# The last half of a decoder layer rebuilt from the output products on, with the embedding gate formed by plain fp32 products

## The edit

The head norm uses the statistics instruction for each head and a square root of ScalarE with a reciprocal. The output projection gives its result turned (128 x 128 products, weights as the stationary side), starts its banks with the residual by a product with the identity, and so gives the turned residual stream from which the high and low parts of the normed tokens are read at once; the natural form is made later by transposes. The roots move from GpSimd to ScalarE, the splits are done in halves by ScalarE and VectorE alone, and the embedding product moves into the mixing steps. The gate takes unsplit weights and unsplit tokens in plain fp32, in two halves of the contraction. The loads of the output weights, the embedding weights and the first unit get places and times of their own. The diff, cut to its core:

```diff
-             [[], [], [("y_values",)]],
-             [[], [], []]]
+             [[], [("ple", 0)], [("y_values",)]],
+             [[], [("ple", 1)], []]]
...
-    return steps + [("out_sgu", 0), ("Ra", own), ("out_more", 0), ("Rb", own), ("y_state",), ("y",), ("out_sgu", 1), ("out_more", 1),
-                    ("y_turn",), ("out_rwkv",)]
+    return steps + [("out_own",), ("Ra", own), ("out_sgu", 0, 0), ("Rb", own), ("y_state",), ("y",), ("out_sgu", 0, 2),
+                    ("out_sgu", 1, 0), ("out_sgu", 1, 2), *[("y_turn", k) for k in range(4)], ("out_rwkv",)]
...
-    SPLIT_TAIL = [i for i, (what, _) in enumerate(TAIL_UNITS) if what not in ("w_out", "w_ple")]
-    TAIL = [("turn", "ffn2")]
-    for j in range(NG + 1):
-        TAIL += [("up", j, 0)] if j < NG else []
-        TAIL += [("turn_hid", j - 1)] if j >= 1 else []
-        TAIL += [("up", j, 1)] if j < NG else []
-        TAIL += [("down", j - 1)] if j >= 1 else []
-    TAIL += [("turn", "ple"), ("gate", 0), ("gate", 1), ("final",)]
-
-    ahead, n = [], 0
...
+    LAST_USE = {n: n - HIGH_SLOTS for n in range(HIGH_SLOTS, len(UNITS))}
...
+    TAIL = [*splits("w1", 1), ("up", 0, 0), ("mean", 0), ("silu", 0), ("up", 0, 1), ("hidden", 0),
+            *splits("w3", 1), ("up", 1, 0), ("silu", 1), ("turn_hid", 0), *splits("w2", 0), ("up", 1, 1), ("hidden", 1),
+            ("turn_nat",), *splits("w1", 2), ("down", 0, 0), ("down", 0, 1)]
+    for j in range(2, NG):
+        TAIL += [*splits("w3", j), ("up", j, 0), ("silu", j), ("turn_hid", j - 1), *splits("w2", j - 1),
+                 ("up", j, 1)]
+        if j < LAST:
+            TAIL += [("hidden", j), *splits("w1", j + 1), ("down", j - 1, 0), ("down", j - 1, 1)]
+    TAIL += [*splits("w2", LAST), ("hidden", LAST), ("down_part", LAST - 1, 0, 0), ("turn_hid", LAST),
+             ("down_part", LAST - 1, 0, 2), ("down", LAST, 0), ("add", 0), ("down", LAST - 1, 1), ("turn", 0),
+             ("down", LAST, 1), ("add", 1), ("gate", 0, 0), ("turn", 1), ("gate", 1, 0), ("mean", 1),
+             ("gate", 0, 1), ("gate", 1, 1), ("gated", 0), ("gated", 1), ("final",)]
...
+        out_units = [nc.alloc_sbuf_tensor_at(f"out_unit{n}", [P, KD, NB], F32, offset=aH_at + n * slot_size) for n in range(2)]
+        w_ple = nc.alloc_sbuf_tensor_at("w_ple", [P, KP, D], F32, offset=wH_at)
+        ple_own = nc.alloc_sbuf_tensor_at("ple_own", [P, D], F32, offset=sq_at)
...
+            def load_out(n):
+                if n == 0:
+                    bank_done(sp, (("AB", PER_HALF - 1), 0))
+                else:
+                    bank_done(sp, (("X64a", OWN), 1))
+                    bank_done(sp, (("AB", OWN - 1), 0))
+                sp.dma_start(out_units[n][:], io["w_out"].rearrange("(k p) c -> p k c", p=P)[:, :, half(n)]).then_inc(out_ready[n], 16)
+
+            def load_ple():
+
+                bank_done(sp, (("AB", PER_HALF - 1), 0))
+                sp.dma_start(w_ple[:], io["w_ple"].rearrange("(k p) c -> p k c", p=P)).then_inc(ple_ready, 16)
...
+            def load_tail(n):
...
+                if n == 0:
+                    bank_done(sp, (("S", PER_HALF - 1), 0))
+                elif n == 1:
+                    bank_done(sp, (("X32b", OWN), 0))
...
+                elif n == 2:
                     for q in range(2):
...
+                elif n < 5:
                     for q in range(2):
...
+                elif n == 5:
+                    bank_done(sp, (("out",), 1))
                 else:
-                    unit_used(sp, i - RING)
-                place = place_of(i)[0]
...
-            def split_low(n):
-                loaded(pool, SPLIT_TAIL[n])
-                pool.wait_ge(t["high"], n + 1)
-                make_low(pool, n, slice(low_from(n), unit_size(SPLIT_TAIL[n]))).then_inc(t["low_pool"], 1)
...
-            def root(i):
-                pool.wait_ge(t["mean"], i + 1)
...
-                pool.tensor_tensor(own_rstd[:], own_ss[:], neg_half[:], ALU.pow).then_inc(t["rstd"], 1)
...
-            def keep():
...
+            def keep_residual():
+
+                for q in range(2):
+                    to = claim((("out",), q))
+                    for i in range(4):
+                        mm(to[:, i * C:(i + 1) * C], ident[:], h_turned[:, 4 * q + i, :], i == 0, False)
...
+            def out_part(n, i, k, last=False):
+                return mm(bank_of((("out",), n))[:, i * C:(i + 1) * C], out_units[n][:, k, i * P:(i + 1) * P], y_out[:, k, :],
+                          False, last)
+
+            def out_sgu(n, first):
                 pe.wait_ge(m["sgu"], 1)
-                out_product(n, KR, KR + 2, True, False)
-
...
+            def ple(n):
+                to = claim((("ple", n), 0))
+                pe.wait_ge(ple_ready, 16)
+                pe.wait_ge(p_ready, 16)
+                for k in range(KP):
+                    done = mm(to, p_own[:, k, :], w_ple[:, k, half(n)], k == 0, k == KP - 1)
+                done.then_inc(full((("ple", n), 0)), 1)
...
+            def turn_y(k):
+                key = (("y_turn", k), 0)
+                to = claim(key)
+                pe.wait_ge(m["y_fin"], 2 * k + 2)
+                pe.transpose(to[:, 0:P], yc[:, k * P:(k + 1) * P], ident[:]).then_inc(full(key), 1)
...
+                for k in range(2):
+                    bank_read(pe, (("y_turn", k), 0))
+                    for n in range(2):
+                        for i in range(4):
+                            out_part(n, i, k)
+                for k in range(2, KR):
+                    bank_read(pe, (("y_turn", k), 0))
                 for n in range(2):
-                    out_product(n, 0, KR, False, True)
-
...
+                    for i in range(4):
+                        out_part(n, i, 2)
+                        done = out_part(n, i, 3, i == 3)
+                    done.then_inc(full((("out",), n)), 1)
...
+            def mean_own():
...
+                for k in range(KD):
+                    done = mm(to[:, 0:1], h_sq[:, k * P:(k + 1) * P], inv_width[:], k == 0, k == KD - 1)
...
+            def gate(n, part):
+                key = (("gate", n, 0), 0)
+                to = claim(key) if part == 0 else bank_of(key)
+                unit = UNIT_AT["w_ple_gate", n]
+                unit_loaded(pe, unit)
+                for k in range(4 * part, 4 * part + 4):
+                    pe.wait_ge(t["n_high"], KD + k + 1)
+                    done = mm(to, n_ple[:, k, :], unit_shape(unit, slots[unit % RING])[:, k, :], k == 0, k == KD - 1)
+                if part == 1:
+                    done.then_inc(full(key), 1)
...
+                copy(h_turned[:], hT[:, :, T - C:T], m["own_kept"])
...
+            def root_y():
+                act.wait_ge(m["y_stats"], 2 * G)
+                act.activation(y_rms[:], y_mv[:, :, 1], ACT.Sqrt, bias=gn_eps[:]).then_inc(m["y_rms"], 1)
...
+            def place_high(key, name, q):
+                src = take(key)
+                for k in range(4 * q, 4 * q + 4):
+                    act.activation((nH if name == "ffn2" else n_ple)[:, k, :], src[:, (k - 4 * q) * P:(k - 4 * q + 1) * P], ACT.Copy,
+                                   scale=vec("norm_" + name, k)).then_inc(t["n_high"], 1)
...
+            def place_out():
                 for q in range(2):
-                    key = (("turn", name), q)
-                    src = take(key)
-                    if name == "ple" and q == 0:
+                    place_high((("out",), q), "ffn2", q)
+                for q in range(2):
+                    act.wait_ge(t["n_ready"], 4 * q + 4)
+                    key = (("out",), q)
+                    act.activation(h_turned[:, 4 * q:4 * q + 4, :], bank_of(key).rearrange("p (k c) -> p k c", c=C),
+                                   ACT.Copy).then_inc(drained(key), 1)
+                    act.wait_ge(drained(key), nth(key))
...
+            def split_high(n, part):
...
+                    unit_used(act, LAST_USE[n])
+                unit_loaded(act, n)
+                at = unit_part(n, part)
+                act.activation(high_of(n)[:, at], slots[n % RING][:, at], ACT.Copy).then_inc(t["high"], 1)
...
+            def mean(i):
...
+                act.activation(own_rms[:, i:i + 1], src, ACT.Sqrt, bias=eps[:], scale=scale).then_inc(t["rms"], 1)
...
+                act.activation(own_rms[:, 2:3], own_ss[:, 1:2], ACT.Sqrt, bias=rms_eps[:], scale=1.0 / D).then_inc(t["rms"], 1)
...
+                slots_of = [(e, k) for e in range(2) for k in range(KR)]
+                for n, (e, k) in enumerate(slots_of):
+                    if k == 0:
+                        take((("y",), e))
+                    dve.bn_stats(y_stats[:, 2 * k + e, :], bank_of((("y",), e))[:, k * HD:(k + 1) * HD]).then_inc(m["y_stats"], 1)
+                    if k == KR - 1:
+                        dve.wait_ge(m["y_stats"], e * G + KR)
+                        for i in range(KR):
```

(154 more changed lines are left out.)

488 lines of the change are left out of this document (213 added, 275 removed).

## What the kernel has to compute

```python
h = x + 0.5 * swiglu(rms_norm(x, norm_ffn1), ffn1_w1, ffn1_w3, ffn1_w2)
z = rms_norm(h, norm_mix) @ w_in
y_rwkv = rwkv7_group(z[..., :RWKV_COLS], ...)      # recurrence, then for each head of 64:
#   y = layer_norm(y, gn_g, gn_b, 64e-5); y = y + sum(r*k*r_k) * v; y = y * g
y_sgu = chunked_sgu_group(z[..., RWKV_COLS:], ...) # 512 columns of a gated MLP
h = h + concatenate([y_rwkv, y_sgu]) @ w_out                     # 1024 x 1024
h = h + 0.5 * swiglu(rms_norm(h, norm_ffn2), ffn2_w1, ffn2_w3, ffn2_w2)
gate = sigmoid(rms_norm(h, norm_ple) @ w_ple_gate)               # 1024 x 1024
h = h + gate * (p @ w_ple)                                       # 256 x 1024
out = rms_norm(h, norm_final)
# swiglu(x, w1, w3, w2) = (silu(x @ w1) * (x @ w3)) @ w2
```

## The kernel as it stood

| quantity | value |
|---|---|
| time, median of 3 runs | 1238.68 us (1238.17 to 1266.4) |
| profiled execution, span of the slowest core (core 7) | 1236.5 us |
| spans of the eight cores | 1221.7 to 1236.5 us |
| busy in the span: PE, DVE, ACT, POOL | 93%, 58%, 32%, 17% |
| mean granted clock, core 7 and core 1 | 0.945, 0.965 |
| moved by DMA | 132.79 MB |

### Profiler output for the unedited kernel

One profiled execution on the slowest core, in us unless ns is written; L12 is line 12 of the kernel. 1 busy time (PEld: TensorE's weight loads), 2 busy tenths in 40 slices (PEclk: granted clock), 3 DMA queues, 4 the chain that ended last, 5 costly groups with the idle time before them and its releaser, 6 DMA issues. The chain is left out here.

```text
span 1236.5 us, 15322 instructions; the slowest of 8 cores (1221.7 to 1236.5 us)
## 1 busy us (share of the span) xinstructions
PE 1150.3 (93%) x6136; PEld 939.6 (76%) x6136; DVE 714.8 (58%) x890; ACT 401.4 (32%) x475; POOL 215.7 (17%) x117
## 2 busy tenths in 40 slices
PE   2698999999999998999999999999899999689986
PEld 1476888888888886888888876677799998368874
DVE  4887666666766765242332527278768625467554
ACT  4333232321323212121212434233422342255643
POOL 1000000000000000000000234125403002359852
PEclk9888999999999998999999999999799999788877
DMA  7012222223212217521412111100255323989850
GB/s 216 17 52 69 97 75 68 86 85 136 84 66 84 75 69 253 178 100 47 153 51 73 52 64 41 34 1 35 43 146 157 77 47 115 336 252 297 259 187 17
DMA packets 70312, 132.79 MB, mean 107 GB/s; under 512 B 29017, under 2 KB 33113, under 8 KB 67554
## 3 DMA queue, kind: packets, MB, share of 16 engines
q1 hardware_dynamic: 67760, 124.40, 31.6%
q10 hardware_dynamic: 2482, 7.41, 1.9%
HBM read 116.59 MB, written 15.20 MB: 107 GB/s over the span
## 5 line engine op out<-in xcount | busy, mean ns | idle before, releaser
L1114 PE MATMUL psum<-b_high,up_high 128*128 128x512 f32 x616 | 243.2, 395 | 24.9 <-DVE b_low L2026 11.4
L1115 PE MATMUL psum<-b_low,up_high 128*128 128x512 f32 x616 | 242.3, 393 | 0.0
L1116 PE MATMUL psum<-b_high,up_low 128*128 128x512 f32 x616 | 242.2, 393 | 0.0
L1114 PEld LDWEIGHTS psum<-b_high,up_high 128*128 128x128 f32 x616 | 117.5, 191 | 51.5 <-issue 22.1
L1114 PE MATMUL psum<-unit_high,down_high 128*128 128x512 f32 x352 | 138.3, 393 | 5.1 <-DVE down_low L2102 5.1
L1115 PE MATMUL psum<-unit_low,down_high 128*128 128x512 f32 x352 | 137.9, 392 | 0.0
L1116 PE MATMUL psum<-unit_high,down_low 128*128 128x512 f32 x352 | 137.9, 392 | 0.0
L1116 PEld LDWEIGHTS psum<-b_high,up_low 128*128 128x128 f32 x616 | 117.2, 190 | 24.6
L1115 PEld LDWEIGHTS psum<-b_low,up_high 128*128 128x128 f32 x616 | 117.3, 190 | 24.5 <-issue 0.2
L1617 ACT ACTIVATE up_high<-up_full 128x1024 fp32r<-128x1024 f32 (+1 forms) x66 | 76.8, 1194 | 174.3 <-DVE up_full L2061 138.8
L961 POOL COPY h_own<-state_space 128x512 f32<-128x512 f32 x1 | 0.7, 672 | 656.1 <-ACT state_space L1690 656.1
(11 more groups left out here) (291 smaller groups left out, 1909.5 us busy)
## 6 DMA issues: line engine op xcount, KB each, us to landing
slot<-in_ffn_w SPq DMA_DIRECT2D x15, 2048.0 KB, 12.0
up_full<-in_ffn_up SPq DMA_DIRECT2D x44, 512.0 KB, 3.8
unit_full<-hid_scr SPq DMA_DIRECT2D x11, 1024.0 KB, 5.9
hid_scr<-stage SPq DMA_DIRECT2D x10, 1024.0 KB, 3.9
down_full<-in_ffn_w SPq DMA_DIRECT2D x16, 512.0 KB, 3.6
raw<-in_w_in ACTq DMA_DIRECT2D x13, 512.0 KB, 3.8
raw<-in_w_in SPq DMA_DIRECT2D x9, 512.0 KB, 3.4
xs<-in_xT SPq DMA_DIRECT2D x8, 512.0 KB, 13.7
```

Of the source, the lines that this page charges most:

```text
L1114: pe.matmul(acc, weights_high, high, start=first, stop=False)
L1115: pe.matmul(acc, weights_high, low, start=False, stop=False)
L1116: return pe.matmul(acc, weights_low, high, start=False, stop=last)
```

## On the chip

Change in run time: -1.0%.

| | before | after |
|---|---|---|
| time, median of 20 runs each, taken side by side | 1242.0 us (from 1237.42) | 1236.17 us (from 1222.12) |
| ratio after / before | | 0.9899, interval 0.9867 to 0.9931 |
| profiled execution, its own time | | 1224.78 us |
| its spans, eight cores | 1221.7 to 1236.5 us | 1212.5 to 1223.0 us |
| PE, DVE, ACT, POOL busy | 93, 58, 32, 17% | 94, 58, 33, 9% |

The change made the kernel 1.0% faster, 12 to 14 us. The ratio is taken from the runs in which no die was slowed, while the medians in the table hold the slowed runs too. The prediction had 36.5 us and a range that ends at 1217 us.

The account below looks back on a forecast made before the run. PE was taken to bound only the third of four end stretches, the second feed-forward's middle; minus 15.5, 2.5, 5 and 14, plus 0 to 1 in mixing, gave minus 36.5 us, so 1202 us, range 1188 to 1217.

Parts of the forecast that it names:

- Head norm and output projection: Last state outputs to second feed-forward: 29.2 us become 13.5 as GpSimd leaves the path; minus 15.5 us.
- Second feed-forward: First 72 products reach 19.16 us without waits, minus 2.5 us; the other 324, 86 us plus turns, minus 5.
- Gate and last norm: Kernel's end, 32.1 us: 16 plain gate products (9 us in all), splits, power, embedding products gone; 18 left, minus 14.
- Mixing chain: Embedding and residual products add about 4 us; kept-token transposes leave, wide output products turn narrower; plus 0 to 1 us.
- The rival that was named: Splits by ScalarE and VectorE in series stall PE 3 us per unit, 1246 us; slower by over 2%: 0.04.
- The other one: Transfers, already at 0.9, hold the middle back and leave about 1216 us; within 2%: 0.13.

Follow-up runs that it names:

- second job: The changed kernel run once more, unchanged, in one job with the kernel with four waits of PE; ratio to the kernel before 0.988 (0.9802 to 0.9959).

## Review

### Why the prediction was right in direction and wrong in size

Forecast were 36.5 us, from 1238.7 to 1202; measured were 12 to 14 (ratio 0.9899, in a second job 0.988). The main cause of the outcome: the change saves about 10 us between the last outputs and the first up product and about 9 us behind the last down product, pays back 3.6 us in the chain of mixing steps, and saves next to nothing in the second feed-forward, 106.6 us before (median of the six cores that were never at 0.81) and 106.1 after (eight cores, second job). In the job of the result itself the kernel after had a granted clock of 0.81 for 30 to 68 us of the feed-forward on every core, which made it 112.7 us. With these stretches, and the start of the chain where it was, the account closes within half a microsecond: 10.5 + 8.7 - 3.6 + 0.5 is 16.1, and the median core went from 1227.5 to 1210.9 us in the second job; with 5.7 lost in the feed-forward instead it is 9.9, and the median core went to 1217.2 us in the job of the result. Term by term:

- **Head norm and output projection (forecast minus 15.5 us): the number was met on the core it was read from, in part by luck, and it was too large as a gain of the kernel.** Core 7 went from 29.2 to 13.7 us, where 13.5 was forecast as a sum: 4 to 5 us of norm, then 5 to 6 of output products, then 2 for the high and low parts. PE in fact never waits in this stretch on any core. The norm (4.7 us) is hidden behind 5.6 us of output products for which its result isn't needed, the products behind the four turns take 7.8 us, and the parts add nothing: a longer term and hidden ones cancel. And 29 us were the stretch of four cores only (29.0 to 29.7). On these one add of 512 columns took 9.17 us, as it began 0.6 us after a subtraction of GpSimd of 9.20 us; on the other four the same add had begun before GpSimd did and took 0.69 us, and the stretch was 17.8 to 20.8 us. Rows of the kernel before, core 7 and then core 1:

```profile
1065.98 9.20 POOL L680 TENSOR_TENSOR low_slot<-slot,high_slot 128x4096 fp32r<-128x4096 f32 x1 [0.98 <-ACT high_slot L1867]
1066.55 9.17 DVE L2342 TENSOR_TENSOR yc<-yc,gn_b 128x512 f32<-128x512 f32 x1
```

```profile
1071.25 0.69 DVE L2342 TENSOR_TENSOR yc<-yc,gn_b 128x512 f32<-128x512 f32 x1
...
1072.74 13.38 POOL L680 TENSOR_TENSOR low_slot<-slot,high_slot 128x4096 fp32r<-128x4096 f32 x2 [3.04 <-ACT high_slot L1867]
```

  The median gain was 10.5 us. The Trainium skill, page "SBUF — State Buffer", section "SBUF: two separate sides", says that VectorE, with two SBUF inputs, and GpSimd take one shared pair of ports as an exclusive lock and that the loser is blocked for the whole instruction; the trace agrees, 9.17 us beside 0.69.

- **Second feed-forward (minus 2.5 and minus 5): the step that failed most.** The prediction took the idle time of PE on one core and counted it as gone with GpSimd. It only went from 9.0 to 7.0 us on a core that was never at 0.81. Where PE had waited 7.9 us for GpSimd's low parts it now waits 3.2 us for VectorE's low parts and 3.2 us for VectorE to read the last up product, which in program order stood behind the split of the last unit; 8 small products for the mean square (1.84 us) and 8 transposes (1.03 us) were added to PE as well (busy 97.7 us before, 99.2 after, with 3.4 us at a granted clock of 0.50 instead of 6.8). With VectorE's read of that up product moved ahead of the split the stretch fell to 103.3 us, which shows 2.8 us of the missing gain. The forecast also stood on a core at the granted clock of 0.81, whose 115.4 us contain some 8 to 9 us that no change of the waits gives back.

- **Gate and last norm (minus 14): right in mechanism, wrong in one size.** The power on GpSimd, its low part and the embedding products did leave; 30.4 to 31.7 us became 21.9 to 22.3, against a forecast of 18. The term of 9 us for the 16 plain gate products was mis-sized. The trace lists two entries for each plain fp32 product, and the prediction took the 16 entries of the output products before (9.61 us) for 16 products, where the kernel has 8. At full clock 16 entries took 7.03 us, so one product costs 0.88 us and the gate 14.1. (The 9.61 us were longer as PE had waited 11.16 us ahead of them and their first 5 us ran at a granted clock of 0.50. In the two rows, core 7 before: busy us of PE, PEld, DVE, ACT and POOL, then PEclk, DMA share, GB/s.)

```profile
1077.65:1082.65 5.00, 5.00 (x6) 2.18 (x7) 0.00 (x0) 3.45 (x1) 1.41 (x1) 0.50 0.89 319
1082.65:1087.10 4.45, 4.45 (x12) 1.86 (x11) 0.69 (x1) 0.00 (x0) 3.10 (x1) 1.00 0.35 126
```

  The 48 fast passes that the plain products replace had taken 12.6 us (0.2625 from start to start at 0.81), or 11 at full clock. With the gate alone changed in the kernel before, the end fell by 3.1 us at full clock and by 0.3 at 0.81: plain products save no PE time at all, only the waits for the splits.

- **Mixing chain (0 to plus 1): mis-sized.** From the first product on nT to the last gv product the chain grew from 101.2 to 104.8 us, on six to eight cores in every run of the new kernel but the one with the banks of before (105.5). PE is idle for at most 0.5 us there, so the sum is that of the products: 3.9 us of embedding products, 2.05 of residual and 2.05 of narrow output products in, two pairs of wide ones of 1.98 us each out, is plus 4. The prediction had about 4 us for the embedding and residual products together, which are 5.95. It had set the transposes of the kept tokens against them, but these stood in another stretch, ahead of the last window product; only the wide output products left the chain. With half of the embedding product left out 1.7 us came back.

- **Not foreseen:** the stretch before the inverses (from the last window product to the first product on nT), 96.3 us before, was 97.2 to 99.7 in eight profiles of kernels with the change. In the seven of these in which all cores start it within 8 us of each other it starts 0.6 to 2.8 us earlier (median of the cores), and its end has hardly moved (959.2 us before, 957.6 to 961.0 in the seven). What PE waits for there are own-tile weights in transfer and ScalarE; with the PSUM banks of the kernel before given back it had its old waits for ScalarE again, and the length stayed within its spread. Its cause stays open.

- **The rival that was named, splits in series that stall PE 3 us for each unit (1246 us), did not come.** PE waits 3.7 us in all for splits. The other one, transfers that hold the middle, is close: with a third of PE's products left out the stretch was 97.6 us and ScalarE waited for weights.

A theory of this study fell too. In the profile after, all cores show 30 to 68 us at 0.81, and kernels with waits put in showed none, so that the clock seemed to take back what denser work gave. Rerun beside the kernel with four waits, the kernel after had none either, and its feed-forward took 10.7 us less. What brought the 0.81 in the job of the result stays open. It was no accident of one execution: in the 11 runs of that job from which the ratio is taken the mean granted clock of each core over the whole kernel was 0.953 to 0.963 at the median, in the six of the second job 0.966 to 0.970. The one profile before has it on two cores of eight.

### What to carry to other kernels

Before a plain fp32 product is priced, count its entries in the trace against the program: here two entries were one product, and the mistake was worth 5 us. Take the time from rows at the clock that the new place will have: the row read here began at 0.50. A wait of PE that is put down to one engine is a gain only if nothing else stands at that place; look for what the program order of the engine that takes over the work will put there. Read such stretches on all cores: the slowest core had the longest form of two stretches at once, and the sum taken from it was no gain of the kernel.

### What the runs showed of the hardware

The granted clock of 0.81 came and went between jobs with the kernel and its work unchanged: 30 to 68 us of the second feed-forward on all eight cores in one profile, none on any in another, with the same products. In the profile before, two cores of one die had it for about 98 us there while the six others had none. It stretches the start-to-start time of a fast pass of 512 columns from 0.23 to 0.2625 us, a factor of 1.14, by less than the clock falls; eight plain fp32 products go from 7.03 to 8.58 us, a factor of 1.22, nearly as much as the clock falls. So a clock seen in one profile has to be seen again in other jobs before it is taken for an effect of a change.

The other low level, 0.50, stood behind waits of PE and made them dearer than they last: with four waits put in, 7.4 us more of idle time on core 1 came with 3.6 us more of busy time for the same products. In the kernel before, the four cores with the long add had 0.50 for 15.7 to 18.5 us of the 29 us between the outputs and the feed-forward, the other four for 4.7 to 6.8.
